# Moving the early token operands in eight pieces, and normalizing x ahead of the first evacuation

## The diff under test

In the scaled layers the move of `early_hi` and `early_lo` over `h_hi` and `h_lo` (two transfers of 2048 KB, issued one after the other in the first group) becomes eight transfers of 512 KB, each of two tiles, issued at three steps of the first group, three of the second and two of the third. In the other three layers the two transfers of 512 KB stay, the second of them four products later. On VectorE, in scaled layers, six of the eight tiles of x are normalized ahead of the first evacuation, the sums N1 and N3 come before the second evacuation and their low parts a turn sooner; in all six layers the first weight sum S3 is put inside the last but one evacuation. ScalarE splits S1 ahead of the last plain SiLU. SyncE loads S1 of the first group ahead of `raw` slot 0.

```diff
--- before.py
+++ after.py
@@ -148,6 +148,11 @@
 def scaled_tiles(f):
 
     return KT if f < N_SCALED else 0
+
+
+def token_copies(f):
+
+    return KT if f < N_SCALED else 2
 
 
 def weight_sums(f):
@@ -613,7 +618,7 @@
 
         def copies_done(f):
 
-            return 32 * (earlier(f, lambda g: 1) + 1)
+            return 16 * (earlier(f, token_copies) + token_copies(f))
 
         def parked(f):
 
@@ -701,11 +706,11 @@
                         eng.wait_ge(e_lo, block_done(f, before + 6))
                         eng.dma_start(raw[:, 1, :], a12).then_inc(s_raw[1], 16)
                     else:
-                        eng.wait_ge(s_wlo, c0 + 1)
-                        eng.dma_start(raw[:, 0, :], a11).then_inc(s_raw[0], 16)
                         eng.wait_ge(e_sum, scaled_done(f, KT) if f < N_SCALED else token_sums_done(f, 4))
                         eng.wait_ge(s_park, parked(f))
                         eng.dma_start(S1[:], a21).then_inc(e_a21, 16)
+                        eng.wait_ge(s_wlo, c0 + 1)
+                        eng.dma_start(raw[:, 0, :], a11).then_inc(s_raw[0], 16)
                         eng.dma_start(A22[:], a22).then_inc(e_a22, 16)
                         eng.wait_ge(s_wlo, c0 + 2)
                         eng.dma_start(raw[:, 1, :], a12).then_inc(s_raw[1], 16)
@@ -870,6 +875,16 @@
                     eng.wait_ge(e_ev, ev_done(f, q, TAKE_C12))
                     act(up_s1, up_s1, ACT.Silu).then_inc(e_act, 1)
 
+                moves = [(0, 1), (0, 3), (0, 5), (1, 1), (1, 3), (1, 5), (2, 1), (2, 3)] if scaled else [(0, 1), (0, 5)]
+
+                def move(q, step):
+                    if (q, step) not in moves:
+                        return
+                    i = moves.index((q, step))
+                    to, of = ((h_hi, early_hi), (h_lo, early_lo))[i % 2]
+                    tiles, columns = (slice(i // 2 * 2, i // 2 * 2 + 2), slice(0, SEQ)) if scaled else (slice(0, 4), slice(HALF, SEQ))
+                    eng.dma_start(to[:, tiles, columns].bitcast(F32), of[:, tiles, columns].bitcast(F32)).then_inc(e_copy, 16)
+
                 def hidden_hi(q):
                     row0 = 2 * (plain + q)
                     eng.wait_ge(e_ev, ev_done(f, q, TIMES1))
@@ -877,13 +892,16 @@
 
                 for p in range(2, 2 * plain - 1):
                     split_hi(pair0 + p + 1, 0)
-                    if scaled and p == 2:
+                    if p == 2:
                         if f == N_SCALED - 1:
                             eng.wait_ge(e_sum, scaled_done(f, KT))
                             for i in range(2):
                                 eng.dma_start(a_parked[:, 4 * i:4 * i + 4, :], xn[i][:]).then_inc(s_park, 16)
-                        normalized_hi()
-                    elif p == (3 if scaled else 2):
+                        if scaled:
+                            normalized_hi()
+                        else:
+                            sums_hi()
+                    elif p == 3:
                         sums_hi()
                     split_hi(pair0 + p + 1, 1)
                     plain_silu(p)
@@ -893,9 +911,9 @@
                 eng.wait_ge(s_used, c0 + 1)
                 a11_hi(0)
                 s2_hi(0)
-                plain_silu(p)
                 eng.wait_ge(s_used, c0 + 2)
                 s1_hi(0)
+                plain_silu(p)
                 plain_hidden(p)
                 eng.drain()
                 eng.sem_inc(s_whi, quad_chunks(f))
@@ -913,9 +931,7 @@
                     if q == 0:
                         eng.sem_inc(s_used, quad_chunks(f))
                         eng.wait_ge(e_lo, block_done(f, 0))
-                        tiles, columns = (slice(0, KT), slice(0, SEQ)) if scaled else (slice(0, 4), slice(HALF, SEQ))
-                        for to, of in ((h_hi, early_hi), (h_lo, early_lo)):
-                            eng.dma_start(to[:, tiles, columns].bitcast(F32), of[:, tiles, columns].bitcast(F32)).then_inc(e_copy, 16)
+                    move(q, 1)
                     block_hi(b + 3, S3[:])
                     if q:
                         eng.wait_ge(e_ev, ev_done(f, q - 1, TIMES0))
@@ -931,6 +947,7 @@
 
                     eng.wait_ge(e_a22, loads_done(f, q))
                     eng.wait_ge(e_used, used(f, b + 2))
+                    move(q, 3)
                     block_hi(b + 5, A22[:])
 
                     eng.wait_ge(e_sum, s4_done(f, q))
@@ -938,6 +955,7 @@
                     block_hi(b + 6, raw[:, 1, :])
 
                     eng.wait_ge(e_used, used(f, b + 4))
+                    move(q, 5)
                     if q < n_quads - 1:
                         a11_hi(q + 1)
                     elif first_slot_free:
@@ -1532,7 +1550,7 @@
                        ALU.subtract).then_inc(s_hidl, 1)
 
                 if f in PLAIN_TURNS:
-                    quad_turns(f, pair0, scaled, turn)
+                    quad_turns(f, pair0, n_rstd, turn)
                 else:
                     if folded:
                         turn(0, 0, ((2, 0),), True)
@@ -1541,7 +1559,9 @@
                         turn(j, 0)
                         turn(j, 1)
 
-            def quad_turns(f, pair0, scaled, turn):
+            def quad_turns(f, pair0, n_rstd, turn):
+
+                scaled = n_rstd is not None
 
                 plain, n_quads = PLAIN_TURNS[f], quads(f)
                 first_slot_free = quad_blocks(f) % 3 == 0
@@ -1621,33 +1641,33 @@
                        ALU.subtract).then_inc(s_hidl, 2)
 
                 if scaled:
-                    turn(0, 0)
-                    normalize(0)
-                    normalize(1)
-                    split_lo(pair0 + 2, 0)
-                    for k in range(2, 6):
+                    split_lo(pair0 + 1, 0)
+                    eng.wait_ge(s_rstd, n_rstd)
+                    for k in range(6):
                         normalize(k)
-                    split_lo(pair0 + 2, 1)
-                    turn(0, 1, ())
+                    split_lo(pair0 + 1, 1)
+                    turn(0, 0, ())
                     normalize(6)
                     normalize(7)
-                    split_lo(pair0 + 3, 0)
+                    split_lo(pair0 + 2, 0)
                     eng.wait_ge(e_sum, scaled_done(f, KT))
                     n1_sum()
                     n3_sum()
+                    split_lo(pair0 + 2, 1)
+                    turn(0, 1, ())
                     t2_sum()
+                    split_lo(pair0 + 3, 0)
+                    n4_sum()
+                    normalized_lo()
                     split_lo(pair0 + 3, 1)
                     turn(1, 0, ())
-                    n4_sum()
                     split_lo(pair0 + 4, 0)
-                    normalized_lo()
+                    first_sums_lo()
                     split_lo(pair0 + 4, 1)
                     turn(1, 1, ())
+                    last_sum_lo()
                     split_lo(pair0 + 5, 0)
-                    first_sums_lo()
                     split_lo(pair0 + 5, 1)
-                    turn(2, 0, ())
-                    last_sum_lo()
                 else:
                     turn(0, 0, ((2, 0),), True)
                     n1_sum()
@@ -1659,8 +1679,7 @@
                     first_sums_lo()
                     last_sum_lo()
                     split_lo(pair0 + 3, 1)
-                    turn(1, 0, ())
-                s3(0)
+                turn(plain - 1, 0, (), False, lambda: s3(0))
                 s1(0)
                 block_lo(0, raw[:, 0, :])
                 s2(0)
```

## What the kernel has to compute

```python
def first_block(...):
    for layer in range(DEPTH):
        ...
        h = rmsnorm(x, ffn_norm[layer])
        x = x + (jax.nn.silu(h @ w_gate[layer]) * (h @ w_up[layer])) @ w_down[layer]
    return rmsnorm(x, final_norm)

def swiglu(x, w_gu, w_down):
    g, u = jnp.split(x @ w_gu, 2, axis=-1)
    return (jax.nn.silu(g) * u) @ w_down

def second_block(...):
    for l in range(DEPTH):
        x = layer_norm(ALPHA * x + 0.5 * swiglu(x, ffn1_w_gu[l], ffn1_w_down[l]), ln1_g[l], ln1_b[l])
        ...
        x = layer_norm(ALPHA * x + 0.5 * swiglu(x, ffn2_w_gu[l], ffn2_w_down[l]), ln3_g[l], ln3_b[l])
    return x
```

## Baseline

| | before |
|---|---|
| median of 3 runs | 3472.91 us |
| the profiled execution's own time | 3470.39 us |
| its span | 3468.6 us |
| TensorE (PE) busy | 3410.4 us, 98% |
| VectorE (DVE) busy | 2531.2 us, 73% |
| ScalarE (ACT) busy | 1571.9 us, 45% |
| GpSimd (POOL) busy | 442.3 us, 13% |
| granted TensorE clock, mean | 0.995 |

### One profiled run, no edit

One profiled execution on the slowest core, in us unless ns is written; L12 is line 12 of the kernel. 1 busy time (PEld: TensorE's weight loads), 2 busy tenths in 40 slices (PEclk: granted clock), 3 DMA queues, 4 the chain that ended last, 5 costly groups with the idle time before them and its releaser, 6 DMA issues.

```text
span 3468.6 us, 50773 instructions
## 1 busy us (share of the span) xinstructions
PE 3410.4 (98%) x19628; PEld 2914.1 (84%) x19628; DVE 2531.2 (73%) x3075; ACT 1571.9 (45%) x2134; POOL 442.3 (13%) x305
## 2 busy tenths in 40 slices
PE   9999999999999999999999999999999999999998
PEld 6777888988777787998899876799879987679996
DVE  8888557934988657963787388899288937978954
ACT  5555443423455443432444256544254424654433
POOL 3333010001333210001000020200030003030002
PEclk9999999999999999999999999999999999999999
DMA  3112334333212234332433221333333332124332
GB/s 125 61 63 72 105 120 148 102 116 115 74 65 69 85 123 144 100 123 95 162 118 121 93 74 56 115 116 101 124 122 110 98 123 89 50 74 151 99 122 97
DMA packets 96254, 357.24 MB, mean 103 GB/s; under 512 B 10672, under 2 KB 14256, under 8 KB 93616
## 3 DMA queue, kind: packets, MB, share of 16 engines
q1 hardware_dynamic: 85824, 305.68, 26.5%
q10 hardware_dynamic: 10224, 48.70, 3.8%
HBM read 321.83 MB, written 16.78 MB: 98 GB/s over the span
## 4 chain that ended last, share of the span: by engine, by line
PE 77%; DVE 14%; DVEq 3%; ACT 2%; issue 2%; DMA 1%; ACTq 0%; SPq 0%
PE ps L2391 13%; PE ps L2393 12%; PE ps L2392 12%; PE ps L2451 9%; PE ps L2452 9%; PE ps L2453 9%; DVE w_lo L1473 3%; PE sc L2391 2%; PE sc L2392 2%; PE sc L2393 2%; DVE cc_out L2247 2%; PE ps L2625 1%; DVE h_lo L2145 1%; ACT w_hi L742 1%; DVE w_lo L1590 1%
## 5 line engine op out<-in xcount | busy, mean ns | idle before, releaser
L1473 DVE TENSOR_TENSOR w_lo<-raw,w_hi 128x1024 fp32r<-128x1024 f32 x369 | 485.2, 1315 | 461.0 <-ACT w_hi L742 438.2
L742 ACT ACTIVATE w_hi<-raw 128x1024 fp32r<-128x1024 f32 x369 | 389.8, 1057 | 817.6 <-PE sc L2393 400.3
L2391 PE MATMUL ps<-h_hi,w_hi 128*128 128x512 f32 x1352 | 568.2, 420 | 7.1 <-DVE w_lo L1473 3.2
L2393 PE MATMUL ps<-h_hi,w_lo 128*128 128x512 f32 x1352 | 529.6, 392 | 0.0
L2392 PE MATMUL ps<-h_lo,w_hi 128*128 128x512 f32 x1352 | 528.6, 391 | 0.0
L855 ACT ACTIVATE w_hi<-raw 128x1024 fp32r<-128x1024 f32 x204 | 216.4, 1061 | 425.2 <-PE ps L2453 205.4
L2452 PE MATMUL ps<-h_lo,w_hi 128*128 128x256 f32 x1272 | 359.9, 283 | 0.0
L2451 PE MATMUL ps<-h_hi,w_hi 128*128 128x256 f32 x1272 | 359.7, 283 | 0.0
L2453 PE MATMUL ps<-h_hi,w_lo 128*128 128x256 f32 x1272 | 359.7, 283 | 0.0
L2391 PEld LDWEIGHTS ps<-h_hi,w_hi 128*128 128x128 f32 x1352 | 254.8, 188 | 88.7 <-issue 38.4
L2391 PE MATMUL ps<-hid_hi,w_hi 128*128 (+1 forms) x792 | 309.8, 391 | 0.0
(11 more groups left out here) (378 smaller groups left out, 7612.6 us busy)
## 6 DMA issues: line engine op xcount, KB each, us to landing
raw<-wts SPq DMA_DIRECT2D x471, 512.0 KB, 3.3
S<-wts SPq DMA_DIRECT2D x51, 512.0 KB, 3.4
A<-wts SPq DMA_DIRECT2D x51, 512.0 KB, 3.3
x<-parked ACTq DMA_DIRECT2D x7, 2048.0 KB, 8.6
parked<-x ACTq DMA_DIRECT2D x24, 256.0 KB, 2.0
h_hi<-early_hi ACTq DMA_DIRECT2D x3, 2048.0 KB, 10.2
h_lo<-early_lo ACTq DMA_DIRECT2D x3, 2048.0 KB, 16.2
parked<-x ACTq DMA_DIRECT2D x3, 2048.0 KB, 9.0
```

The lines of the kernel that those rows point to most:

```text
L742: act(w_hi[:, s].rearrange("p a b -> p (a b)"), raw[:, s, :], ACT.Copy).then_inc(s_whi, 1)
L1473: tt(w_lo[:, s].rearrange("p a b -> p (a b)"), raw[:, s, :], w_hi[:, s].rearrange("p a b -> p (a b)").bitcast(F32), ALU.subtract).then_inc ...
L2391: mm(out, w_hi[:, s, b, :], hi, start=start, stop=False, skip_group_check=True)
L2393: return mm(out, w_lo[:, s, b, :], hi, start=False, stop=stop, skip_group_check=True)
```

## A guess before measuring

TensorE, busy 98% of the span, was taken as the bound, so only idle time could be won. 3 x (5 + 0.7) = 17 us off 3472.9 gave 3456 us, range 3450 to 3464.

## Measured

The edit saved 0.94% of the run time.

| | before | after |
|---|---|---|
| median | 3472.84 us (4 runs, 3470.17 to 3473.60) | 3439.45 us (4 runs, 3438.91 to 3440.38) |
| ratio, 95% interval | | 0.9906 [0.9894, 0.9918] |
| profiled execution, own time | 3470.39 us | 3439.08 us |
| its span | 3468.6 us | 3437.3 us |
| TensorE busy | 3410.4 us | 3399.7 us |

A forecast was written before the change was run, and what follows sets the result against it.

The forecast's parts named there:

- the sum of 17 us: Three scaled layers, each 5 us of long wait plus 0.7 us of short waits, taken off 3472.9 us.
- the long wait: TensorE's 5.6 us wait at the hand-over in each scaled layer; 5 us of it taken as gain per layer.
- the short waits of the first group: Remaining 0.9 us of waits per scaled layer at the hand-over; 0.7 us taken as gain.
- The load of the A block behind the moves sets the wait, and pieces remove it.: Second group's A load, 10.8 us behind two 2048 KB moves, lands some 6 us sooner with pieces, covering 5.6 us.
- The reserve of 0.6 us per layer: Part of the 5.6 us wait per scaled layer not counted as gain, since only 5 us was taken.
- TensorE is busy 98%, so only its idle time can be won, and the sum counts idle time alone.: Whole span: gain only from idle time; waits for low weight halves are 20.4 us in all.
- The earlier sums take most of 0.9 us per layer.: Starting first sums earlier shortens the chain before second and third product by about 1.2 us, removing 0.7 us per layer.
- The other three layers can give almost nothing.: Of six layers at the hand-over, the three with scaled operands hold nearly all of the 20.4 us.
- Normalizing x ahead of the evacuation costs nothing.: Six tiles of under 0.75 us fit in VectorE's 5.98 us idle before the split at 487.04.
- The rival: Pieces over three groups delay loads eight times per layer, about 1 us each, 24 us in all; about 3480 us; slower 0.03.

## Afterwards

### Why the direction was right and the size half of the measured one

**The main cause of the outcome.** In each of three layers, two moves of 2048 KB were issued one after the other and filled the DMA engines (share 1.01). Two 512 KB weight loads for the second group, issued behind them, took 10.9 and 10.8 us to their use, and TensorE stood still for about 6 us waiting for what is computed after both. Its granted clock fell to half meanwhile, and the matmuls behind the wait ran slower for 3 to 5 us more. With the moves alone cut into eight pieces and spread over three groups, the kernel took 3445.4 us against 3472.3; with everything else of the change but the two whole moves kept, it took 3462.9; with both, 3439.45. So 27 us of the 33 are had by the moves by themselves. The last 6 us come from the new order, which ends the short waits of the first group.

The DMA queues of two issuing engines were no help against each other: the load sat on SyncE's, the moves on ScalarE's. By the Trainium skill, DMA: Bandwidth & Descriptors, section "Issuing engines are not separate DMA queues", transfers run on the same 16 engines and interleave whoever issued them; the trace agrees, with the load of the A block at 10.8 us beside the moves and 3.4 us once they were spread.

**Step by step, against the sum of 17 us.** The numbers come from the two traces.

| term | predicted | measured |
|---|---|---|
| the long wait, three layers | 3 x 5 = 15 | 5.87 + 6.25 + 5.67 = 17.8 |
| half speed behind it | 0 | 2.38 + 1.37 + 1.78 = 5.5 |
| the short waits of the first group | 3 x 0.7 = 2.1 | 2.04 + 2.00 + 2.00 = 6.0 |
| the other three layers and the rest | 0 | 1.9 |
| sum | 17 | 31.3 (the spans: 31.3) |

(The long wait is the start of the first matmul behind it less the start of the first product behind the short waits and four products of 2.876 us: 568.13 - 550.75 - 11.50, or 5.87 before rounding. The half-speed loss is the length of the next product less 2.876: 5.26, 4.24 and 4.66 us.)

- *The load of the A block behind the moves sets the wait, and pieces remove it.* The moves did set it and the pieces did remove it, but I had named one load of two. The load of `raw`, issued 1.7 us earlier, held VectorE and ScalarE until 564.03; after it A's cost 0.38 us more, none and 0.18 us in the three layers, so A's 6 us sooner would not have covered the wait alone. The pieces freed both. A's fell from 10.8 to 3.4 us, but with no piece beside it; with one beside it, in the kernel with the moves alone, it took 4.4 us, as in the 4 to 5 us that I had taken. The reserve of 0.6 us per layer was not needed, as the wait went whole: 17.8 us for 15.
- *TensorE is busy 98%, so only its idle time can be won, and the sum counts idle time alone.* This is the step that failed most: a wait of 6 us was priced at no more than 6 us, and 10.7 of the 31.3 us came off TensorE's busy time. The granted clock fell to 0.50 before the wait was over and came back only 3 to 5 us after the matmuls did. The column of the granted clock in the windows of the kernel before had the number, and I had not looked at that stretch. With the clock at half, a product of 24 matmuls took up to 5.26 us in place of 2.88. It costs 5.5 us here. The Trainium skill, TensorE: Matmul & The Clock Gate, section "What's actually happening", states that the array's clock is halved by inactivity and that activity releases it, between 1.2 and 2.4 GHz; the trace agrees, 1.00 before the wait, 0.50 at its end.
- *The earlier sums take most of 0.9 us per layer.* The mechanism held, the term was mis-sized by three. The profile lists the three short waits at 0.41, 0.43 and 0.52 us, but the starts of the products were 3.48, 3.57 and 3.62 us apart in place of 2.88, which is 2.0 us in all. I had also left the third wait, for an evacuation, out. With the new order and the whole moves, no such wait was left and the kernel gained 9.5 us; which of the moved pieces of work ended them was not tested apart. The third wait also went with the moves alone.
- *The other three layers can give almost nothing.* Nearly: their first two products took 6.2 us together and take 5.75 now, 0.5 us for each layer. That is 1.4 of the 1.9 us.
- *Normalizing x ahead of the evacuation costs nothing.* Right. It ran from 482.14 to 486.21 in VectorE's idle time, and the split behind it came no later against the split ahead of it.
- *The rival, pieces that each delay a load by 1 us, 3480 us.* It did not come: TensorE's waits for the low halves sum to 0.2 us over the whole kernel. A way to lose all of the gain does exist, but is another one: with all eight pieces issued at once ScalarE was held for 9.7 us by its own issues, and the kernel took 3471.9 us.

The last 2 us between the spans (31.3) and the medians (33.4) are not explained by one trace each. The profiled execution of before took 3470.39 us, near the low end of its runs. Later runs of it spread over 4.4 us (3470.91 to 3475.31), the four of the changed kernel over 1.5 us. The loss at half speed differed from layer to layer (1.4 to 2.4 us), so it may differ between executions as well; that was not measured.

### What to carry to other kernels

A background transfer that is in no hurry should be issued in pieces, a few steps apart, so that at most one of them stands ahead of the loads that the critical engine needs soon; the distance in time did most of it here (16.5 of 23.4 us with pieces as large as before), and small pieces issued all at once gave nothing, as the engine that issued them was held up. When a wait of TensorE of several us is priced, read the granted clock of the windows around it and add the matmuls that run at half speed behind it: here 5.5 us on top of 17.8. When a load is late, look for others issued near it: here two had to come sooner, and either of them alone would have kept nearly all of the wait. And read a short wait from the starts of the work on both sides, not from the idle time listed.

### What the runs showed of the hardware that I had not expected

- ScalarE's own issues held it up. Two 512 KB moves went out in 0.56 and 0.61 us; the six that followed at once took 1.25 to 1.81 us each, and nothing else ran on ScalarE from 544.35 to 554.03. Two of 2048 KB one after the other went out in 0.56 and 0.62 us. What limit the issues ran into was not tested.
- The granted clock fell in the midst of a wait whose first part still read 1.00 (562 to 566 us), and it was still at 0.50 over 570 to 572, with TensorE busy all of that time. In the hand-overs waits of 0.4 to 0.6 us left it at 1.00, those of 4.4 us and more did not. In between it went both ways: elsewhere in the kernel before a wait of 2.02 us that ended at 2118.80 was followed by a mean of 0.61 from 2119 to 2122 us, and the same wait in the changed kernel, 2.01 us up to 2089.85, left it at 1.00.
- Each wait that the kernel before has listed at 0.41 to 0.52 us in its first group made its product start 0.60 to 0.75 us late.
